# DeltaNet of each tile in small steps between the expert picks of the tile ahead

### Which function is being tuned?

```python
def step(state, inp):                       # DeltaNet, one chunk of 64 tokens, 4 heads
    qk_n, qd_n, kd_n, u_n, w_n, cd_n = inp
    v_new = u_n - einsum(w_n, state)
    o_n = einsum(qd_n, state) + einsum(qk_n, v_new)
    state = state * cd_n + einsum(kd_n, v_new)
    return state, o_n
...
o = rms_norm(o, o_gain) * silu(z)
h = x + concatenate([pool_out, o]) @ w_out
...
hf = rms_norm(h)                            # then, for each tile of 128 tokens:
u = expert_u[experts]                       # (128, 128, 1024)
act = gelu(einsum('td,tkd->tk', hf, u))
vv = expert_v[experts]
h = h + einsum('tk,tkd->td', gates * act, vv)
out = rms_norm(h)
```

### What does the change do?

DeltaNet is cut into 35 steps for a pair of heads. Both pairs of tile 0 run step by step ahead of the picks, with the products for all 16 routing weights (32 halves) between them. The pairs of tile t+1 run between the picks of tile t, one step at a pick, the first pair from pick 7, the second from pick 39; the output projection, the norm and the transposes of tile t+1 follow between picks 69 and 85. TensorE's step of a pick stands ahead of that pick's two weighted-sum products, those of VectorE and ScalarE behind that pick's dot product and diagonal matrix. So that the ring buffers are free for the picks, q, k, v, silu(z) and the pooled part are stored to HBM ahead of DeltaNet and loaded again by tile. GpSimd's part of DeltaNet goes to VectorE. There are 4 diagonal matrices instead of 8.

```diff
-        with nc.Block() as block:                 # DeltaNet of all tiles
...
-                in_pairs(pool.Fori, tile)
...
-                with act.Fori(HEADS_FIRST, TILES) as t:
-                    keep_turned(t)
...
+        STEPS = 35
+        FIRST_SLOT = (7, 39)
+        WEIGHTS = 8
+        HALVES = 4 * PHEADS
+        PROJECT = (69, 71, 74, 76)
...
+        def deltas(q, n):
+
+            return [(q - first, 2 * n + b) for b, first in enumerate(FIRST_SLOT) if 0 <= q - first < STEPS]
...
+                def delta(s, u):                  # TensorE
...
+                    elif s in range(5, 5 + 3 * NL, 3):
+                        n = (s - 5) // 3
+                        pe.wait_ge(D["lower_made"], nth(u, n, NL))
...
+                        two(at.half[1], at.dec, at.row).then_inc(D["prod_made"], 1)
+                    elif s in range(6, 6 + 3 * NL, 3):
+                        n = (s - 6) // 3
+                        pe.wait_ge(D["prod_kept"], nth(u, n, NL))
+                        if n > 0:
+                            pe.wait_ge(D["level_done"], nth(u, n - 1, NL))
+                        if n < NL - 1:
+                            two(at.half[2], at.inv_t, at.dec)
+                        two(at.half[3], at.dec, at.inv_t).then_inc(D["corr_made"], 1)
...
+                for s in range(STEPS):            # TensorE, ahead of the picks
+                    delta(s, 0)
+                    delta(s, 1)
+                    if s >= WEIGHTS:
+                        weight_product(s - WEIGHTS)
+                for n in range(STEPS - WEIGHTS, HALVES):
+                    weight_product(n)
+                pe.wait_ge(w_out_in, 16)
+                for part in range(4):
+                    project(0, part)
                 turn(0)
...
-                project(1, 0)
-                project(1, 1)
...
+                    for q in range(PICKS):        # TensorE, the picks of tile t
+                        j, k = q // TOPK, q % TOPK
+                        if not last:
+                            for s, u in deltas(q, t + 1):
+                                delta(s, u)
+                        pe.wait_ge(X["diag_made"], t * PICKS + q + 1)
+                        for half in range(2):
+                            m = PE.matmul(sums[t % 2][half], diag[k % DIAGS], ring[k % RING][:, DM + half * HALF:DM + (half + 1) * HALF],
+                                          start=(q == 0), stop=(q == PICKS - 1))
+                        m.then_inc(X["used"], 1)
```

More of the change, by code:

```diff
@@ L39 @@
 LOW = -3.0e38
+WORK = 9952
+DIAGS = 4
 class Chain:
@@ L152, in build @@
         hn_t = ring_mem[:, 2 * TILES * HALF:2 * TILES * HALF + DB * SEQ]
-        mix = Cut(work)
+        TH = TILES * HEADS
+        lasting = Cut(work)
+        marks = lasting(N_MARKS)
+        ones, level = marks[:, 0:P], marks[:, P:]
+        log_dec, log_sum, beta, beta_dec, dec_end = (lasting(TH) for _ in range(5))
+        out_gain = lasting(2)[:, 0:1]
+        o_stat = [lasting(8) for _ in range(2)]
+        ends = [lasting(4) for _ in range(2)]
+        mix = Cut(work[:, lasting.at:])
         masks = mix(N_MASKS)
-        ones, causal, after = (masks[:, n * P:(n + 1) * P] for n in range(3))
-        level_mask = [masks[:, (3 + n) * P:(4 + n) * P] for n in range(6)]
-        inv_count = masks[:, 9 * P:]
+        causal, after = masks[:, 0:P], masks[:, P:2 * P]
+        inv_count = masks[:, 2 * P:]
         small = mix(64)
@@ L343, in _ @@
                 sp.dma_start(w_out, a["w_out"]).then_inc(w_out_in, 16)
+                sp.wait_ge(z_silu, 1)
+                for b in range(2):
+                    sp.dma_start(z_tiles[:, b, :, :].rearrange("t p k -> p t k"),
+                                 z_all.rearrange("p (t k) -> p t k", t=TILES)[:, :, b * 2 * P:(b + 1) * 2 * P]).then_inc(z_stored, 16)
+                sp.wait_ge(pool_kept, 8)
+                for g in range(4):
+                    sp.dma_start(pool_tiles[:, :, g * P:(g + 1) * P].rearrange("t p k -> p t k"),
+                                 pool_t[:, g * SEQ:(g + 1) * SEQ].rearrange("p (t k) -> p t k", t=TILES)).then_inc(pool_stored, 16)
+                for u in range(12):
+                    if u < 8:
+                        sp.wait_ge(normed, u + 1)
+                    else:
+                        sp.wait_ge(silu_made, u + 1)
+                    b, h = u % 4 // 2, u % 2
+                    sp.dma_start(kept_tiles[u // 4, :, b, :, h * P:(h + 1) * P].rearrange("t p k -> p t k"),
+                                 qkv_t[:, u * SEQ:(u + 1) * SEQ].rearrange("p (t k) -> p t k", t=TILES)).then_inc(qkv_stored, 16)
+                sp.wait_ge(z_stored, 16 * 2)
+                sp.wait_ge(pool_stored, 16 * 4)
+                sp.wait_ge(qkv_stored, 16 * 12)
             @block.tensor
@@ L926, in build, with __init__, place, nth @@
         dots, scored_gelu, weights = cut(TOPK), cut(TOPK), cut(TOPK)
+        state = cut(HEADS * P)
         f_stat, n_stat = stat[:, 0:4], stat[:, 4:8]
         ring = [ring_mem[:, n * 2 * DM:(n + 1) * 2 * DM] for n in range(RING)]
+        NL, Q_SCALE, W = len(LEVELS), HD ** -0.5, 2 * P
+        class Places:
+            def __init__(self, take, banks, stats):
+                (self.dec, self.row, self.solve, self.scores, self.v_beta, self.k_beta, self.keys, self.q_dec,
+                 self.inv_t) = (take(W) for _ in range(9))
+                self.half = [b[:, n * W:(n + 1) * W] for b in banks for n in range(2)]
+                self.sums, self.means, self.roots, self.rstds = (o_stat[stats][:, 2 * n:2 * n + 2] for n in range(4))
+                self.ends = ends[stats]
+        spare = Cut(ring_mem[:, 4 * 2 * DM:])
+        places = [Places(cut, bank[3:6], 0), Places(spare, [bank[0], bank[1], bank[6]], 1)]
+        w_query = [spare(DM + NKEYS) for _ in range(4)]
+        w_query_in = [sem(f"w_query_in{n}") for n in range(4)]
+        raw_t = qkv_t.rearrange("p (n h s) -> p n h s", n=3, h=HEADS)
+        def place(u):
+            return places[1 if u == 1 else 0]
+        def nth(u, i, each):
+            return 2 * i + u + 1 if u < 2 else each * u + i + 1
+        def pair(ap):
+            return ap.rearrange("p (h c) -> p h c", h=2)
+        def over_pair(ap):
+            return ap.unsqueeze(1).to_broadcast([P, 2, P])
+        def raw(u, kind):
+            if u < 2:
+                return raw_t[:, kind, 2 * u:2 * u + 2, 0:P]
+            at = place(u)
+            return pair((at.q_dec, at.inv_t, at.keys)[kind])
+        names = ("rhs_made", "rows_made", "k_in", "qv_in", "turned_kv", "diff_made", "exps_made", "inv_t_made", "inv_turned",
+                 "queries_made", "inv_made", "lower_made", "kv_scaled", "prod_made", "prod_kept", "corr_made", "inv_done",
+                 "level_done", "uw_made", "uw_kept", "ws_made", "v_new_made", "gain_made", "state_made", "o_made", "o_kept", "mean_made",
+                 "root_made", "z_in", "gated", "gated_turned", "mixed_made")
+        D = {n: sem("d_" + n) for n in names}
         names = ("hf_made", "hf_turned", "hf_kept", "scored", "picked", "gates_made", "gates_scaled", "used", "dot_made", "gelu_made",
@@ new lines, in load_z @@
+                def load_z(u):
+                    sp.wait_ge(D["ws_made"], nth(u, 1, 2))
+                    sp.dma_start(place(u).k_beta, z_tiles[u // 2, u % 2, :, :]).then_inc(D["z_in"], 16)
+                for n in range(4):
+                    load_query(n)
+                load_x(0)
+                load_pool(0)
+                load_x(1)
+                for n in range(4, 2 * PHEADS):
+                    load_query(n)
+                    if n == 9:
+                        load_z(0)
+                        load_z(1)
@@ new lines, in _ @@
+                load_pool(1)
+                load_keys(2)
+                load_others(2)
+                for t in range(TILES - 1):
+                    if t > 0:
+                        store(t - 1)
+                        load_x(t + 1)
+                    load_keys(2 * t + 3)
+                    load_z(2 * t + 2)
+                    load_others(2 * t + 3)
+                    if t > 0:
+                        load_pool(t + 1)
+                    if t < TILES - 2:
+                        load_keys(2 * t + 4)
+                    load_z(2 * t + 3)
+                    if t < TILES - 2:
+                        load_others(2 * t + 4)
@@ L1022, in _ @@
             def _(act):
+                def delta(s, u):
+                    at = place(u)
+                    if s == 2:
+                        act.wait_ge(D["diff_made"], u + 1)
+                        A.activation(at.dec, at.dec, ACT.Exp)
+                        A.activation(at.row, at.half[0], ACT.Exp).then_inc(D["exps_made"], 1)
+                    elif s == 5:
+                        act.wait_ge(D["inv_turned"], u + 1)
+                        act.wait_ge(D["queries_made"], u + 1)
+                        A.activation(at.row, at.half[0], ACT.Copy).then_inc(D["inv_made"], 1)
```

(187 more changed lines are left out.)

642 lines of the change are left out of this document (224 added, 418 removed).

### What does the profiler show before the change?

One profiled execution on the slowest core, in us unless ns is written; L12 is line 12 of the kernel. 1 busy time (PEld: TensorE's weight loads), 2 busy tenths in 40 slices (PEclk: granted clock), 3 DMA queues, 4 the chain that ended last, 5 costly groups with the idle time before them and its releaser, 6 DMA issues.

```text
span 3404.2 us, 29357 instructions
## 1 busy us (share of the span) xinstructions
PE 2891.4 (85%) x8340; PEld 1424.5 (42%) x8340; DVE 2136.0 (63%) x4933; ACT 1351.8 (40%) x3773; POOL 1250.7 (37%) x1224
## 2 busy tenths in 40 slices
PE   8999677778889888988898889889988988888887
PEld 5444566654444333433343334334433433333332
DVE  1276444436666667666666776666666666667664
ACT  2043222223444444444444444444444444444443
POOL 1000222104444444444454444444444444444343
PEclk9999799989999999999999999999999999999999
DMA  3011000039999999999999999999999999999997
GB/s 127 28 37 62 1 1 0 0 117 378 414 414 422 421 421 421 405 422 421 417 412 421 422 403 422 422 421 401 421 421 421 402 421 422 421 417 421 420 421 331
DMA packets 164945, 1122.69 MB, mean 330 GB/s; under 512 B 18112, under 2 KB 23744, under 8 KB 33472
## 3 DMA queue, kind: packets, MB, share of 16 engines
q0 software_dynamic: 147456, 1073.81, 76.2%
q1 hardware_dynamic: 17344, 47.23, 3.7%
HBM read 1112.58 MB, written 8.39 MB: 329 GB/s over the span
## 4 chain that ended last, share of the span: by engine, by line
DMA 37%; PE 29%; ACT 6%; DVE 4%; issue 1%; POOL 0%; ACTq 0%; POOLq 0%; DVEq 0%
DMA ring_mem<-in_experts,work 37%; PE bank L1298 22%; PE bank L1279 5%; DVE ring_mem L1211 3%; PE bank L1269 2%; ACT work L1068 2%; ACT work L1064 1%; ACT L1062 1%; ACT L1033 1%; ACT work L1062 1%; POOL ring_mem L974 0%; PE bank L813 0%; PE bank L1259 0%; ACT L1042 0%; ACT work L1033 0%
## 5 line engine op out<-in xcount | busy, mean ns | idle before, releaser
L1298 PE MATMUL bank<-ring_mem,work 128*128 128x512 f32 x4096 | 1941.0, 616 | 330.4 <-ACT work L1068 325.8
L1211 DVE CUSTOM_DVE_ANT_0 ring_mem<-ring_mem,work 128x1024 f32<-128x1024 f32 x1024 | 1254.9, 1225 | 751.7 <-DMA ring_mem<-in_experts,work 749.5
L974 POOL DMA_INDIRECT ring_mem<-in_experts,work x1024 | 1111.8, 1086 | 1440.3 <-PE bank L1298 1361.1
L1298 PEld LDWEIGHTS bank<-ring_mem,work 128*128 128x128 f32 x4096 | 751.6, 193 | 1472.3 <-ACT work L1068 751.3
L1062 ACT ACTIVATE work<-work 128x1 f32<-128x1 f32 x1024 | 207.4, 203 | 1354.0 <-DVE work L1211 1348.8
L1068 ACT ACTIVATE work<-kept,work 128x128 f32<-128x128 f32 x1024 | 411.2, 402 | 33.5
L1064 ACT ACTIVATE work<-work 128x1 f32<-128x1 f32 x1024 | 301.5, 294 | 33.2
L1279 PE MATMUL bank<-late,work 128*128 128x256 f32 x1024 | 247.0, 397 | 31.3 <-ACT late L820 19.1
L1279 PEld LDWEIGHTS bank<-late,work 128*128 128x128 f32 x1024 | 203.3, 200 | 89.1 <-issue 27.1
L355 PE MATMUL bank<-ring_mem,late 128*128 128x512 f32 x512 | 221.9, 592 | 1.1 <-PEq L189 1.1
L721 PE MATMUL bank<-ring_mem 128*128 128x128 f32 x960 | 137.5, 304 | 34.6 <-DVE ring_mem L661 10.6
(11 more groups left out here) (193 smaller groups left out, 1946.3 us busy)
## 6 DMA issues: line engine op xcount, KB each, us to landing
ring_mem<-in_experts,work POOLq DMA_INDIRECT x1024
late<-in_wc SPq DMA_DIRECT2D x16, 512.0 KB, 3.3
work<-in_w_query SPq DMA_DIRECT2D x10, 512.0 KB
x_all<-in_w_out SPq DMA_DIRECT2D x1, 4096.0 KB, 12.6
work<-in_x SPq DMA_DIRECT2D x8, 512.0 KB
out<-work SPq DMA_DIRECT2D x8, 512.0 KB
work<-mixed_tiles SPq DMA_DIRECT2D x7, 512.0 KB
work<-in_w_query SPq DMA_DIRECT2D x6, 576.0 KB, 4.9
```

Source lines behind the costliest of these rows:

```text
L974: G.indirect_dma_start(ring[k % RING], None, a["experts"], bass.IndirectOffsetOnAxis(ap=pick_now[:, k:k + 1], axis=0)).then_inc(got[k % RI ...
L1211: V.tensor_tensor_reduce(out=row, in0=row, in1=hf_tile[t % 2], scale=1.0, scalar=0.0, op0=ALU.mult, op1=ALU.add, accum_out=dots[:, k:k + 1 ...
L1298: m = PE.matmul(sums[t % 2][half], diag[k % RING], ring[k % RING][:, DM + half * HALF:DM + (half + 1) * HALF], start=(at(j, START) and k = ...
```

### How long did it take before?

| | before |
|---|---|
| time, median of 3 runs (lowest to highest) | 3407.98 us (3406.42 to 3410.16) |
| the profiled execution: time, span | 3405.97 us, 3404.2 us |
| TensorE busy | 2891.4 us (85%) |
| VectorE busy | 2136.0 us (63%) |
| ScalarE busy | 1351.8 us (40%) |
| GpSimd busy | 1250.7 us (37%) |
| bytes moved, mean rate | 1122.69 MB, 330 GB/s |
| granted TensorE clock, mean | 0.967 |

### Did it help?

The edit saved 8.2% of the run time.

| | before | after |
|---|---|---|
| time, median (lowest to highest) | 3407.2 us (3404.49 to 3410.16) | 3129.03 us (3127.29 to 3133.39) |
| ratio to before, 95% interval | | 0.9185 (0.9169 to 0.9201) |
| span of the profiled execution | 3404.2 us | 3125.5 us |
| TensorE busy | 2891.4 us (85%) | 2813.5 us (90%) |
| VectorE busy | 2136.0 us (63%) | 2162.4 us (69%) |

The kernel is 278 us faster. These windows of the changed kernel answer to the three stretches of the earlier trace rows: DeltaNet of tile 0, then projection, norm and first picks up to the first gather, then the picks.

What follows compares the result with a forecast made beforehand. The prediction took the gathers to set the pace of the picks, with TensorE just fitting under them. Start of picks 473 us, picks 2637 us and allowance 30 us gave 3140 us, between 3085 and 3215.

Steps and rivals of the forecast that it cites:

- Start of the picks: Ahead of the picks: they begin near 352 + 6 + 70 + 45 = 473 us instead of 767.
- TensorE just fits: In the 67 picks with DeltaNet: TensorE needs 160 us and some 6 us of hand-offs, against 172 us of gather.
- A gather's flight covers single stalls: Among the picks: a gather's flight of 15 to 16 us covers single stalls.
- Allowance of 30 us: Among the picks: 25 us over seven tiles for stalls and 5 us for reloading tiles.
- The way to slower, waits of TensorE at nearly every step: Ahead of the weighted sum: 0.7 us at each of 67 picks in seven tiles, 330 us, near 3440; slower: 0.06.

### Why the prediction came out as it did

The main cause of the 278 us is that the picks start 295.7 us earlier (first gather issued at 471.8 instead of 767.5 us), and that the picks, which keep the DMA engines at a share of 1.00 to 1.01 before and after, take DeltaNet of seven tiles along for 16 us. With that DeltaNet left out the picks took 2637.5 us, against 2653.7 us with it and 2636.7 us before the change.

- **Start of the picks.** Forecast at 473 us, measured 471.8. Its parts: 352 and 6 us for the stores ahead of DeltaNet, 358 us (354 measured), 70 us for tile 0's DeltaNet (75.0 measured, as one chain with the weight products between its steps), 45 us for projection, norm and heads (42.8 measured). That the sum is only 1 us off is luck: the misses of +5, -4 and -2 us nearly cancel.
- **TensorE just fits.** Forecast: 160 us of work and 6 us of hand-offs in the 67 picks with DeltaNet, against 172 us of gather. TensorE was busy 303.2 us instead of 283.6 us in a tile, 20 us more where 29 were forecast, and the DMA share stayed at 1.00 to 1.01. The sum left out two of the four parts of the output projection, which lie in the same picks and took 3.60 us of TensorE each. The other engines were put too low: 25 us more on VectorE (19 forecast, without the 8.8 us a tile that GpSimd had before and VectorE took over) and 16 us more on ScalarE (8 forecast). That TensorE only just fits is borne out by making 36 of DeltaNet's matmuls in each pair twice: TensorE was busy 16 us longer in each tile, and the kernel took 75.1 us more, 3204.16 us; later results for the other engines are part of that.
- **A gather's flight covers single stalls.** This step failed, because it was taken by itself although TensorE was forecast to just fit. The flight was put at 15 to 16 us; the row that it was read from has 16.25 us, and the median of the changed kernel is 13.7 us. But after one stall of 3.64 us in each tile the rate fell to 393 to 398 GB/s for 37 us. TensorE waited there at pick 40 for a copy that ScalarE had only at pick 41. With DeltaNet of tiles 1 to 7 left out the same wait was there, 5.00 us long, and the rate behind it was 409 to 421 GB/s in six tiles, where the changed kernel had 385 to 400: without DeltaNet TensorE had room to catch up. With it, TensorE was busy in all of the 37 us behind the stall, so it caught up late and gave the buffers back late. In these runs a flight covered the stall only where TensorE had slack behind it. With the first pair begun three picks earlier, which takes the wait away and also the three picks with steps of both pairs, the kernel took 3120.83 us, 8.2 us less. With a whole pair at one pick 10 us of a hole of 49 us were covered.
- **Allowance of 30 us** (25 for stalls, 5 for reloading q, k, v, z by tile). The picks took 17.0 us longer, 16 of it DeltaNet: too large by 13 us, which is most of why 3140 lies above the measured 3129.03 us (the sum ends at the span, 3125.5 us). A tile without DeltaNet but with the reloads had a period of 329.0 us against 326.4 before, so the reloads and the moved work cost some 2.6 us a tile, 18 us over seven where 5 were allowed for the reloads. Yet the whole of the picks was no longer than before, since the first 128 gathers, issued over 334.1 us before the change, took 316.0 us without DeltaNet, 18.1 us less. That the two cancel was not forecast, so the small miss of the total owes something to luck. Before the change the picks of the first tile also carried the products for 10 of the 16 routing weights; that these are the 18.1 us is argued, not measured.
- **The way to slower, waits of TensorE at nearly every step.** Such waits, 0.7 us at each pick with DeltaNet, would have made it near 3440 us. That did not come about with one step at each pick in front of the weighted sum. How the steps lie decides, though: the same steps behind the weighted sum cost 15.5 us, since VectorE and ScalarE then get each result one sum (1.72 us) later, and all 35 steps of a pair at one pick made the kernel 272 us slower than before the change (3678.7 us, one run), partly at a granted clock of 0.50.

Two levels of explanation should be kept apart. That DeltaNet hides under the gather is shown. How its remaining 16 us divide is not. Moving the first pair brought back 8.2 of them, by ending the wait at pick 40, the doubled steps, or both. The other 7.8 vanish only with DeltaNet itself, and whether the 20 us of TensorE's work or many small hand-offs cause them was not told apart.

The gather's own rate is 420 to 422 GB/s in the undisturbed windows, and it sets the floor: 1073.81 MB of rows at 421 GB/s are 2551 us of the 2654 us that the picks took. The Trainium skill, "DMA: Bandwidth & Descriptors", section "Where 436 GB/s comes from", puts the ceiling of the ports at 435 GB/s, which these windows stay below. For HBM it names about 358 GB/s per core, the half of a stack's 716 GB/s for each of two cores, as what binds transfers between HBM and SBUF. That share does not bind this program, which runs on one core: by it, as an estimate, the rows alone would take 3000 us, more than all the picks took.

### What carries over to other kernels?

A stage bound by latency (323 us without any transfer) is well put inside a stage bound by DMA, and the gain to forecast is the earlier start of the transfers, less what the tightest engine can't fit. Cut such work into small steps, and set each step where its result is out before the consumer's next turn: against picks without DeltaNet (3113.06 us) the same work cost 16 us in steps in front of the sum, 31 us behind it, and 566 us in two pieces a tile. Then look for a step that waits for one which another engine's program has later, above all where the waiting engine is full afterwards: starting one half of the work three picks earlier, so that no such wait was left and the halves no longer overlapped, gave back 8.2 of the 16 us.

### What had not been expected of the hardware

- A short stall can show in the transfer rate late and for long: TensorE stood from 1575.8 to 1579.44 us, and the rate was 393 to 398 GB/s from 1583 to 1620 us. GpSimd sat idle for 5.42 and 5.75 us ahead of two gathers around that stall. It need not show at all: with DeltaNet left out GpSimd sat idle for 3.75 and 6.29 us around a stall of 5.00 us, and the rate behind it was 421 GB/s in the same tile.
- TensorE can be busy in nearly all of 61.36 us (61.14 us, granted clock 1.00) with the gather still at 420 GB/s. A full engine in a window is no proof that it sets the pace there.
- A table load of ScalarE stood in the way of the copy for which TensorE waited; it takes 1.28 us in every row of the trace (92 loads for the gelu in 118.0 us). The Trainium skill, "ScalarE: Activation LUTs", section "What ACT_TABLE_LOAD costs", measures about 1283 ns for it, and the trace agrees to the nanosecond (mean 1283 ns). The change brought 28 more of these loads ahead of the gelu (64 before, 92 after). Half of them come with DeltaNet among the picks: with it left out there were 78.
